# The last 1 MB unit of a weight stream, loaded in two transfers of 108 and 20 partitions

### What is the reference?

```python
mod = jax.nn.silu(c) @ w_ada[layer] + b_ada[layer]
sh_m, sc_m, gt_m, sh_f, sc_f, gt_f = jnp.split(mod[:, None, :], N_MOD, axis=-1)
...
x = x + gt_m * mixed
h = rmsnorm(x, norm_ffn_g[layer]) * (1 + sc_f) + sh_f
x = x + gt_f * peer_ffn(h, w_pq[layer], sub_keys[layer], u_emb[layer], v_emb[layer])
return rmsnorm(x, norm_final_g)
...
# peer_ffn: eid are the ids of the chosen experts
u = u_emb[eid]
act = jax.nn.gelu(jnp.einsum('thkd,td->thk', u, xb), approximate=False)
vv = v_emb[eid]
return jnp.einsum('thk,thkd->td', gate * act, vv)
```

### Which lines change?

The last unit of the stream (unit 51 of 0 to 51, the last quarter of the `gt_f` weights) is issued as two transfers one after the other on the same queue, of its partitions 0 to 107 and 108 to 127. Its bytes and its buffer are the same. Each transfer adds 16 to the buffer's semaphore, and TensorE waits for both.

```diff
+UNEVEN = N_UNITS - 1
+FIRST_ROWS = 108
...
-                sp.dma_start(unit(n)[:], stream[n]).then_inc(slot_loaded[n % RING], 16)
+                if n == UNEVEN:
+                    for part in (slice(0, FIRST_ROWS), slice(FIRST_ROWS, P)):
+                        sp.dma_start(unit(n)[part, :], stream[n, part, :]).then_inc(slot_loaded[n % RING], 16)
+                else:
+                    sp.dma_start(unit(n)[:], stream[n]).then_inc(slot_loaded[n % RING], 16)
...
             def loaded(n):
-                e.wait_ge(slot_loaded[n % RING], 16 * (n // RING + 1))
+                transfers = n // RING + (2 if n == UNEVEN else 1)
+                e.wait_ge(slot_loaded[n % RING], 16 * transfers)
```

### What does the profiler show before the change?

One profiled execution on the slowest core, in us unless ns is written; L12 is line 12 of the kernel. 1 busy time (PEld: TensorE's weight loads), 2 busy tenths in 40 slices (PEclk: granted clock), 3 DMA queues, 4 the chain that ended last, 5 costly groups with the idle time before them and its releaser, 6 DMA issues.

```text
span 284.4 us, 3558 instructions; the slowest of 8 cores (282.5 to 284.4 us)
## 1 busy us (share of the span) xinstructions
PE 172.2 (61%) x1423; PEld 78.8 (28%) x1423; DVE 137.4 (48%) x356; ACT 38.1 (13%) x94; POOL 42.4 (15%) x46
## 2 busy tenths in 40 slices
PE   0694696996699999995558452347533433433433
PEld 0561165443343446553143121111000000000000
DVE  0333023069971889904030858707454445445552
ACT  2340030000103100123002013101000000000020
POOL 3000000000000000000000274115763233500000
PEclk9999568999799999998559955555555555555555
DMA  6999999999999999999999999999999999999950
GB/s 154 310 343 328 344 333 336 347 345 345 331 348 330 316 350 331 350 333 335 348 324 347 350 343 325 343 324 335 351 334 346 341 332 334 349 332 338 303 199 20
DMA packets 13551, 91.21 MB, mean 321 GB/s; under 512 B 1664, under 2 KB 1936, under 8 KB 3040
## 3 DMA queue, kind: packets, MB, share of 16 engines
q1 hardware_dynamic: 7920, 54.87, 56.7%
q0 software_dynamic: 5328, 33.90, 35.2%
q10 hardware_dynamic: 288, 2.23, 2.8%
HBM read 90.86 MB, written 0.13 MB: 320 GB/s over the span
## 4 chain that ended last, share of the span: by engine, by line
DMA 61%; PE 22%; DVE 6%; issue 4%; SPq 4%; POOL 3%; POOLq 0%; ACT 0%; DVEq 0%
DMA ring<-stream 37%; PE ps L800 14%; DMA ring<-experts,eid 12%; DMA ring<-experts,half_id 11%; SPq L300 4%; DVE ring L520 3%; PE ps L765 1%; PE ps L1026 1%; POOL ring L323 1%; POOL ring L332 1%; PE ps L790 1%; PE ps L808 1%; PE ps L969 1%; PE ps L853 1%; PE ps L770 1%
## 5 line engine op out<-in xcount | busy, mean ns | idle before, releaser
L1026 PE MATMUL ps<-ring,lhs 128*32 128x256 f32 x256 | 34.6, 631 | 51.2 <-DVE lhs L717 46.0
L323 POOL DMA_INDIRECT ring<-experts,eid x28 | 31.9, 1138 | 193.5 <-DVE eid L673 157.6
L800 PE MATMUL ps<-ring,h 128*128 128x512 f32 x128 | 58.8, 617 | 0.0
L726 DVE CUSTOM_DVE_ANT_0 shared<-ring,shared 128x1024 f32<-128x1024 f32 x32 | 39.3, 1229 | 37.1 <-DMA ring<-experts,eid 34.6
L800 PEld LDWEIGHTS ps<-ring,h 128*128 128x128 f32 x128 | 24.8, 198 | 30.2 <-issue 30.1
L765 PE MATMUL ps<-ring,c_col 128*32 128x256 f32 x192 | 19.3, 550 | 20.8 <-DMA ring<-stream 20.8
L1026 PEld LDWEIGHTS ps<-ring,lhs 128*32 128x32 f32 x256 | 7.3, 140 | 78.5 <-issue 69.8
L520 DVE CUSTOM_DVE_ANT_0 ring<-ring,c_row 128x1024 f32<-128x1024 f32 x24 | 27.8, 1219 | 0.1
L437 ACT ACTIVATE gelus<-dots 128x1 f32<-128x1 f32 x32 | 6.4, 202 | 74.4 <-DVE dots L726 74.4
L339 ACT ACTIVATE shared<-ps 128x512 f32<-128x512 f32 (+1 forms) x16 | 7.8, 516 | 62.9 <-PE ps L808 24.9
L765 PEld LDWEIGHTS ps<-ring,c_col 128*32 128x32 f32 x192 | 6.8, 142 | 32.3 <-DMA ring<-stream 25.5
(11 more groups left out here) (203 smaller groups left out, 165.5 us busy)
## 6 DMA issues: line engine op xcount, KB each, us to landing
ring<-stream SPq DMA_DIRECT2D x52, 1024.0 KB, 32.1
h<-xT ACTq DMA_DIRECT2D x1, 1152.0 KB, 8.7
h<-keys_in ACTq DMA_DIRECT2D x1, 1024.0 KB, 12.0
ring<-experts,eid POOLq DMA_INDIRECT x28, 34.1
kiwi<-kiwi_in POOLq DMA_DIRECT2D x1, 288.0 KB, 11.4
tab<-tables SPq DMA_DIRECT2D x1, 192.0 KB, 27.3
ring<-experts,half_id POOLq DMA_INDIRECT x8, 32.8
out<-wide_junk SPq DMA_DIRECT2D x1, 128.0 KB, 1.7
```

Of the source, the lines that this page charges most:

```text
L323: pool.indirect_dma_start(out=unit(n)[:], out_offset=None, in_=experts, in_offset=bass.IndirectOffsetOnAxis(ap=eid[:, j:j + 1], axis=0)).t ...
L726: e.tensor_tensor_reduce(u_prod, unit(n)[:, 0:D], h_spread, 1.0, 0.0, ALU.mult, ALU.add, dots[:, j:j + 1]).then_inc(dot_ready, 1)
L800: last = e.matmul(ps[:, banks[c], :], h[:, k, P * c:P * c + P], block_w, start=(k == 0), stop=(k == KC - 1))
L1026: last = e.matmul(ps[quarter(dq), EXPERTS, 0:DQ], lhs[j % LHS_RING][:], unit(n)[:, first:first + DQ], start=(j == 0), stop=(j == N_GATHERS ...
```

### How fast was the old version?

| what | before |
|---|---|
| time, median of 3 | 287.45 us (286.73 to 287.67) |
| profiled execution, its time | 286.62 us |
| its span on the slowest core (core 2) | 284.4 us |
| spans of the eight cores | 282.5 to 284.4 us |
| bytes moved, mean rate over the span | 91.21 MB, 321 GB/s |
| TensorE, VectorE, GpSimd busy | 61%, 48%, 15% |
| chain that ended last: DMA, TensorE, VectorE | 61%, 22%, 6% |

### Faster or slower?

New time over old: 1.0098, so slower.

The change makes the kernel slower: 290.4 us (289.48 to 290.81) against 287.56 us (286.73 to 288.54) of the kernel before, measured side by side. The ratio is 1.0098, with a 95% interval of 1.0068 to 1.0128. That is 2.8 us.

What follows compares the result with a forecast made beforehand. The prediction took DMA transfers to bound 135 to 245 us and the last engines to run out to set the end. About a third of the 3.1 us bound gave 287.45 - 1.0 = 286.4 us, range 284.6 to 288.7.

Steps and rivals of the forecast that it cites:

- Transfers bound this stretch: From 135 to 245 us the DMA share is 0.99 at 339 GB/s, and the change removes no byte.
- Where the last unit lands hardly matters: After its landing at 190.44 us TensorE has earlier experts until about 200 us, so landing 2 us later is caught up.
- A second issue costs nothing that the end sees: Issuing a second transfer on the SyncE queue for the last unit adds nothing to the kernel's end time.
- The step that failed: Only which of the 16 DMA engines carry the last unit can reach the end; a row of 8 KB costs 0.39 us.
- expected relief of the stragglers: Engines running out last, 273 to 278 us, likely carry fewer rows: at most 3.1 us saved, about a third taken.
- The way to slower that the prediction named: A straggler gets three more rows of 0.39 us, moving the end out by 1.2 us to 288.6; slower had chance 0.30.

### Why was the prediction wrong?

The forecast was 286.4 us (284.6 to 288.7), 1 us faster; the kernel took 290.4 us, 2.8 us slower and beyond the range.

**Main cause.** Where a unit that is cut by partitions passes, nearly every packet of the core becomes slower, those of other transfers too. From 175 to 191 us the engines of the slowest core stay fully busy (share 1.01) and move 269 GB/s in place of 328: 16 us x 59 GB/s = 0.94 MB, which is 2.8 us at 339 GB/s. Over the eight cores this is 2.7 us in the mean, of which a few faster us right behind the dip give back about 0.5. The median 8 KB packet goes from 309 ns to 460 to 506 ns, the gathers' packets alike. The kernel is bound by these transfers up to its end, so the loss reaches the end: the last v halves land 2.8 us later.

**"Transfers bound this stretch"**, from 135 to 245 us, was right, and it is why the loss was not hidden.

**"Where the last unit lands hardly matters"** was right in the main: with the unit cut by columns it landed 11.4 us after the one ahead of it, and the kernel lost only 0.41%. After the change it landed 4.8 us later, and the end moved by 2.8 us, about what the transfers had lost in rate.

**"A second issue costs nothing that the end sees"** was not refuted, but it was not shown either: with the unit cut into two transfers by columns, which has the same second issue and wait, the packets kept their 309 ns, and the kernel lost 0.41% (0.19 to 0.62), or 1.2 us. So a second issue costs at most that much. Part of it is the price of 256 packets of 4 KB (an estimated 0.6 us by their durations); the rest was not resolved.

**The step that failed** is the one that said that what can reach the end is which engines carry the unit, with a row of 8 KB priced at 0.39 us. That took the rate of 339 GB/s as given and only moved rows between engines; but the cut itself lowers the rate, by 59 GB/s for 16 us on the slowest core. With the unit cut into 112 and 16 partitions, where the row count can be the same on all 16 engines and the packet counts fit that, the low rate remained (270 to 298 GB/s over the cores) and the kernel took 0.62% longer (0.36 to 0.88). With 64 and 64 partitions it took 0.94% longer. The expected relief of the stragglers, the engines that run out last, did not show: in the last 14 us before the last gather landed, an engine stood idle for 3.0 us in the mean before and for 3.6 us after, over the 16 engines of each of the eight cores. With cuts that can give all 16 engines the same it was 3.0 us (112 and 16 partitions) and 3.8 us (columns), so whether the 0.6 us come from the cut is open. The way to slower that the prediction named, three more rows on a straggler and 1.2 us, was the wrong mechanism as well, and less than half of the loss.

**Shown and not shown.** It is shown that the cut by partitions makes the packets slow and not the second transfer: with the cut by columns they take 309 ns again. It is shown that it needs neither the gathers nor the place in the stream: with unit 29 split instead, an earlier one that passes while the stream runs alone, the rate from 100 to 110 us fell from 343 to 232 GB/s. And splitting all four last units cost 4.94%. No run had a transfer over fewer partitions by itself; every one cut a unit in two. Why such a cut slows the others is argued, not shown: in a whole unit each engine could have its own partitions to write, and in a cut one it writes partitions that belong to another engine, so that both wait.

The Trainium skill, "DMA: Bandwidth & Descriptors", section "The descriptor swizzle", says that in a 128-partition transfer each engine writes the partitions of one SBUF port of its own; no run here shows ports, but that whole units and the column cut keep the 309 ns, and that these all but vanish in every cut by partitions, is in keeping with it. A collision at the source instead was not tried with a run of its own and stays a rival; the gathers, which read scattered rows and take 309 ns in two thirds of their packets before the change, speak against it, but only indirectly.

The Trainium skill, "DMA: Bandwidth & Descriptors", section "Why a DMA increments its semaphore by 16 and not by 1", gives 12 and 10 engines for 108 and 20 partitions; the count of packets agrees, with 6 more than before (12 + 10 - 16), 7 more for 120 and 8, and 16 more for 112 and 16. So the numbers of engines are in keeping with the Trainium skill; which engines they were and how many rows each took, no run shows. Nor did it matter: with all 16 engines on both parts the dip was there too.

### What carries over to other kernels?

In a kernel bound by its loads, as this one is, keep each load over all 128 partitions; if one has to be cut, try columns first, which cost 0.41% here against 0.62 to 0.98% for the four cuts by partitions. When a transfer changes shape, read GB/s beside the DMA share: a share near 1 with a lower rate means that packets have become slower, and here the loss fell on the stream and the gathers alike. A row count for each engine is not a cost model until a run has shown that the rate holds.

### What did the runs show of the hardware that was not expected?

- One split unit of 1 MB among 91 MB lowers the rate of the stream and the gathers for some 12 to 18 us, from about 176 us on, long after its issue ended at 149.3 us.
- Usual packets are of two kinds: about two thirds of the 8 KB packets take 309 ns (26.5 GB/s an engine), and the rest stretch the mean to about 383 ns. In the dip the 309 ns packets all but disappear.
- Right behind the dip the rate is above the usual one for a few us: in the best 2 us of each core between 191 and 199 us it is 406 to 426 GB/s by the packet records, where 339 is usual, and 84 to 98% of the packets take 305 to 320 ns. So a part of the loss comes back. The cause was not looked into.
- Four split units in a row cost 14.6 us, 3.7 us each (3.1 to 4.1); one alone cost 2.8 us (2.0 to 3.7).
